# Transposed input tiles before the adaLN pairs, five projection chunks accumulated between them, and a packed down product for the decode rows

## What was changed

The input tiles are loaded first, scaled by their norm in place and transposed plainly into `xT`. The eight `w_ada` blocks (each now with its own buffer) follow in four pairs, a shift block with the scale block of the same columns. Each pair gives scale and shift of two slices of 128 input columns; VectorE applies them to `xT` with the columns on the partitions, ScalarE and then VectorE (even slices) and GpSimd (odd slices) make the high and the low part of the whole slice of 1088. Under the next pair TensorE adds these two slices to five open projection chunks in five PSUM banks. The three bias-row products, made after adaLN before, now come first, and the cache is transposed in block 2.

In the FFN's down product the low part of the decode rows lies right behind their high part, so both are one stationary block of 128 columns: a unit of the ninth tile takes four matmuls in place of six (it also takes in the low-low product), and its sums hold the two parts in different rows. After the last group two matmuls add them up, with the ninth tile put before the seventh and the eighth there.

```diff
+ADA_PAIRS = [(j, ADA_FIRST // 2 + j) for j in range(ADA_FIRST // 2)]
+
+FIRST_CHUNKS = [(0, 0), (0, 1), (0, 2), (1, 0), (1, 1)]
...
+def y_order(last):
+
+    return [0, 1, 2, 3, 4, 5, 8, 6, 7] if last else list(range(NT))
...
+        ahl = place("ahl", [128, 2, 2 * TOK], F32R, 186368)
+        ah, al = ahl[:, :, 0:TOK], ahl[:, :, TOK + DEC:2 * TOK]
...
             load_x(1)
-            for j in range(4):
-                load_ada(j)
+            sp.dma_start(tab[:, :], I["tab"]).then_inc(ld_tab, 16)
+            sp.dma_start(onehot[:, :], I["onehot"]).then_inc(ld_tab, 16)
+            for t in range(2, NT):
+                load_x(t)
+            load_w(0)
+            load_w(1)
+            for pair in ADA_PAIRS:
+                for j in pair:
+                    load_ada(j)
...
+            def turned_half(t):
+
+                key, r = ("x", t, 0), rows_of(t)
+                bank = t_wait_full(dve, key)
+                nc.vector.tensor_copy(xT[:, 0:4, 128 * t:128 * t + r],
+                                      bank[:, :].rearrange("p (j r) -> p j r", r=128)[:, :, 0:r]
+                                      ).then_inc(freed(key), 1)
...
+            def modulated(i):
+
+                k = 2 * i
+                dve.wait_ge(ada_cols, 2 * i + 2)
+                for part in range(2):
+                    m = 8 * part + k
+                    link(nc.vector.tensor_tensor(
+                        modT[:, m:m + 2, :], S[0][:, 256 + 2 * m:256 + 2 * m + 4].rearrange("p (j g) -> p j g", g=2),
+                        cols[:, 48 + m:50 + m].rearrange("p (j a) -> p j a", a=1).broadcast_to([128, 2, 2]), ALU.add))
+                link(nc.vector.scalar_tensor_tensor(
+                    out=scaleA[:, 0, k:k + 2, :], in0=modT[:, 8 + k:10 + k, :], scalar=1.0,
+                    in1=cols[:, 16 + k:18 + k].rearrange("p (j a) -> p j a", a=1).broadcast_to([128, 2, 2]),
+                    op0=ALU.add, op1=ALU.mult))
+                for kk in (k, k + 1):
+                    for g, rows in enumerate((slice(0, SEQ), slice(SEQ, TOK))):
+                        last = nc.vector.tensor_scalar(xT[:, kk, rows], xT[:, kk, rows], scaleA[:, 0, kk, g:g + 1],
+                                                       modT[:, kk, g:g + 1], ALU.mult, ALU.add)
+                    last.then_inc(x_modulated, 1)
+                low_x(nc.vector, k)
...
+                high_x(2 * i)
+                high_x(2 * i + 1)
+            for b, c in FIRST_CHUNKS:
+                chunk_evac(b, c)
+                if (b, c) == (0, 2):
+                    split_w(2)
...
+                        p = min(n, SEQ - c0)
+                        last = pool.tensor_tensor(al[:, slot, c0:c0 + p], hv[:, u % 2, 0:p],
+                                                  ah[:, slot, c0:c0 + p].bitcast(F32), ALU.subtract)
+                        if p < n:
+                            last = pool.tensor_tensor(ahl[:, slot, TOK:TOK + DEC], hv[:, u % 2, p:n],
+                                                      ah[:, slot, SEQ:TOK].bitcast(F32), ALU.subtract)
+                        last.then_inc(a_lo, 1)
...
+            def first_chunks(i, which):
+
+                for k in (2 * i, 2 * i + 1):
+                    pe.wait_ge(x_lo[k % 2], i + 1)
+                for b, c in which:
+                    for k in (2 * i, 2 * i + 1):
+                        chunk_rows(b, c, k)
...
+            for i, pair in enumerate(ADA_PAIRS):
+                for part, j in enumerate(pair):
+                    ada_products(j, 2 * i + part)
+                    if i:
+                        if i == 1 and part == 0:
+                            pe.wait_ge(w_lo, 2)
+                            pe.wait_ge(r_out, 3)
+                        first_chunks(i - 1, FIRST_CHUNKS[2:] if part else FIRST_CHUNKS[:2])
+                    ada_transposes(j, 2 * i + part)
+            first_chunks(len(ADA_PAIRS) - 1, FIRST_CHUNKS)
...
+                    if last_group and (t, half) == (7, 0):
+                        add_parts(18 * g + u - 2)
                     pe.wait_ge(y_added, 18 * g + u + 1)
                     for b in range(2):
-                        for p, (ap, wp) in enumerate(((ah, dh), (ah, dl), (al, dh))):
-                            last = pe.matmul(YB[u % 3][:, :], ap[:, b, y_cols(t)],
-                                             wp[:, b, 512 * half:512 * half + 512],
-                                             start=(b == 0 and p == 0), stop=(b == 1 and p == 2))
+                        if t < 8:
+                            parts = [(ah[:, b, 128 * t:128 * t + 128], dh), (ah[:, b, 128 * t:128 * t + 128], dl),
+                                     (al[:, b, 128 * t:128 * t + 128], dh)]
+                        else:
+                            parts = [(ahl[:, b, SEQ:TOK + DEC], dh), (ahl[:, b, SEQ:TOK + DEC], dl)]
+                        for p, (ap, wp) in enumerate(parts):
+                            last = pe.matmul(YB[u % 3][:, :], ap, wp[:, b, 512 * half:512 * half + 512],
+                                             start=(b == 0 and p == 0), stop=(b == 1 and p == len(parts) - 1))
                     last.then_inc(y_done, 1)
+
+            def add_parts(done):
+
+                pe.wait_ge(fold_made, 1)
+                pe.wait_ge(y_added, YBANKS + done)
+                for half in range(2):
+                    last = pe.matmul(S[1][0:DEC, 512 * half:512 * half + 512], fold[:, :],
+                                     yacc[:, 8, 512 * half:512 * half + 512], start=True, stop=True)
+                last.then_inc(y_folded, 1)
...
```

More of the change, by code:

```diff
@@ L271, in build @@
         adarow = place("adarow", [128, ADA_W], F32, 63488)
-        csil = then("csil", [128, KB, 32])
+        xT = place("xT", [128, KB, TOK], F32, 0)
+        xsq = place("xsq", [128, D], F32, 40960)
+        csil = place("csil", [128, KB, 32], F32, 64512)
         hTh = place("hTh", [128, KB, TOK], F32R, 65536)
@@ L277, in build @@
         wl = then("wl", [128, 2, KB, 128], F32R)
-        ada_more = place("ada_more", [128, 2, KB, ADA_W], F32, base[0] - 2 * 8 * KB * 128)
+        ada_first = [place(f"ada_first{j}", [128, KB, ADA_W], F32, (65536 if j < 4 else 100352) + 8 * TOK * (j % 4))
+                     for j in range(ADA_FIRST)]
+        base[0] = 159744
+        xin = place("xin", [128, NT, D], F32, 159744)
+        base[0] = 159744
         iqT = then("iqT", [128, 2, TOK])
         ikD = then("ikD", [128, KEYS])
-        late = base[0]
         qst = then("qst", [128, 2, TOK])
@@ L439, in build @@
         ld_cache = sem("ld_cache")
-        ld_ada = [sem(f"ld_ada{i}") for i in range(4)]
-        ld_x = [sem(f"ld_x{i}") for i in range(2)]
+        ld_ada = [sem(f"ld_ada{j}") for j in range(ADA_FIRST)]
+        ld_more = [sem(f"ld_more{i}") for i in range(2)]
+        ld_x = [sem(f"ld_x{t}") for t in range(NT)]
         ld_w = [sem(f"ld_w{i}") for i in range(2)]
@@ L457, in build @@
         pchain = sem("pchain")
-        hi_ready = sem("hi_ready")
-        lo_ready = [sem(f"lo_ready{i}") for i in range(2)]
+        x_hi = sem("x_hi")
+        x_lo = [sem(f"x_lo{i}") for i in range(2)]
         w_hi = sem("w_hi")
@@ L600, in load_ada @@
             def load_ada(j):
[L601 to L605, removed]
+                if j < ADA_FIRST:
+                    to, ready = ada_first[j][:, :, :], ld_ada[j]
+                else:
+                    to, ready = ada[:, j % 2, :, :], ld_more[j % 2]
+                    if ada_turn(j)[1]:
+                        sp.wait_ge(ada_used, ada_turn(j)[1] + 1)
+                sp.dma_start(to, I["w_ada"].rearrange("(k p) n -> p k n", p=128)
+                             [:, :, ADA_W * j:ADA_W * (j + 1)]).then_inc(ready, 16)
             def load_x(t):
-                if t >= 2:
-                    sp.wait_ge(xn_ready, t - 1)
                 src = I["x_p"][128 * t:128 * (t + 1), :] if t < 8 else I["x_s"]
-                sp.dma_start(xin[0:rows_of(t), t % 2, :], src).then_inc(ld_x[t % 2], 16)
+                sp.dma_start(xin[0:rows_of(t), t, :], src).then_inc(ld_x[t], 16)
             def load_w(b):
@@ L789, in _ @@
             sp.wait_ge(gu_done, 6 * FGROUPS)
-            for part, rows in enumerate((slice(0, 128), slice(64, 128))):
-                n = rows.stop - rows.start
-                sp.dma_start(gate2[rows, part, :], g_dram[16 + 8 * part:24 + 8 * part, :]
+            for part, n in enumerate((128, DEC)):
+                sp.dma_start(gate2[0:n, part, :], g_dram[16 + 8 * part:24 + 8 * part, :]
                              .rearrange("(a k) c -> a (k c)", a=1).broadcast_to([n, D])).then_inc(ld_gate2, 16)
@@ L831, in low_w @@
                                    wh[:, b % 2, :, 0:n].bitcast(F32), ALU.subtract).then_inc(w_lo, 1)
-            for t in range(3):
+            for t in range(NT):
                 pool.wait_ge(x_squared, t + 1)
                 rsqrt_mean(stat[0:rows_of(t), t:t + 1], D, rms_ready)
[L837 to L844, removed]
```

(171 more changed lines are left out.)

154 lines of the change are left out of this document (56 added, 98 removed).

## The program it belongs to

```python
mod = silu(c) @ w_ada + b_ada                      # 6 x 1024 columns, one row per group
sh1, sc1, ga1, sh2, sc2, ga2 = split(mod, 6)
h = rms_norm(x, g_pre_mix) * (1 + sc1) + sh1
z = h @ w_in                                       # 2628 columns: 21 blocks here
...
h = rms_norm(x, g_pre_ffn) * (1 + sc2) + sh2
g, u = split(h @ w_gate_up)
x = x + ga2 * rms_norm((silu(g) * u) @ w_down, g_post_ffn)
```

## The kernel as it stood

| what | before |
|---|---|
| time, median of 3 (lowest to highest) | 1698.48 us (1698.22 to 1698.94) |
| profiled execution, its span | 1697.77 us, 1696.0 us |
| TensorE busy in the span | 1549.6 us (91%) |
| VectorE, ScalarE, GpSimd busy | 756.1, 551.9, 418.7 us |
| TensorE busy in 0 to 20, 20 to 45, 45 to 67, 67 to 90 us | 7.5, 19.5, 11.0, 19.0 us |
| share of full clock granted there | 1.00, 1.00, 1.00, 0.85 |
| two successive 1 MB blocks of `w_ada` begin to be used at | 11.73 and 14.64 us |
| the four turning matmuls of one `w_ada` block | 1.01 us |

### Its profile

One profiled execution on the slowest core, in us unless ns is written; L12 is line 12 of the kernel. 1 busy time (PEld: TensorE's weight loads), 2 busy tenths in 40 slices (PEclk: granted clock), 3 DMA queues, 4 the chain that ended last, 5 costly groups with the idle time before them and its releaser, 6 DMA issues.

```text
span 1696.0 us, 24163 instructions
## 1 busy us (share of the span) xinstructions
PE 1549.6 (91%) x9163; PEld 1328.3 (78%) x9163; DVE 756.1 (45%) x1760; ACT 551.9 (33%) x1133; POOL 418.7 (25%) x343
## 2 busy tenths in 40 slices
PE   5699999995588888979999999999999999999996
PEld 2486899994345566647879899998999989999895
DVE  0603799996877777753430312303122130321305
ACT  1735322212366666662443212121111221112112
POOL 0511111110100000044556231332213222231315
PEclk9999999997599999969999999999999999999998
DMA  8310357623244444341343111112011011110006
GB/s 274 100 44 26 107 171 226 189 65 98 54 121 116 122 136 122 92 153 37 97 135 104 50 31 44 49 37 62 25 49 49 25 51 48 49 49 25 0 1 124
DMA packets 147336, 142.50 MB, mean 84 GB/s; under 512 B 11981, under 2 KB 129038, under 8 KB 147258
## 3 DMA queue, kind: packets, MB, share of 16 engines
q1 hardware_dynamic: 146026, 137.01, 27.3%
q0 software_dynamic: 1232, 4.46, 1.4%
HBM read 122.14 MB, written 19.29 MB: 83 GB/s over the span
## 4 chain that ended last, share of the span: by engine, by line
PE 80%; DVE 8%; issue 3%; ACT 3%; DMA 2%; POOL 2%; SPq 1%; DVEq 0%; POOLq 0%; ACTq 0%
PE S L1957 31%; PE PJ L1716 14%; PE T L1972 11%; PE PJ L1972 5%; PE S L1821 4%; DVE sc L1523 3%; PE S L1918 3%; PE PJ L1918 3%; PE T L1796 2%; PE PJ L1896 2%; DMA ada_more<-in_w_ada 1%; DVE scrap L1344 1%; PE S L1735 1%; PE S L1665 1%; ACT aT L1112 1%
## 5 line engine op out<-in xcount | busy, mean ns | idle before, releaser
L1957 PE MATMUL S<-h2h,gh 128*128 128x352 f32 (+1 forms) x1056 | 348.0, 330 | 7.5 <-POOL gl L891 4.0
L1957 PE MATMUL S<-h2h,gl 128*128 128x352 f32 (+1 forms) x1056 | 347.0, 329 | 0.0
L1957 PE MATMUL S<-h2l,gh 128*128 128x352 f32 (+1 forms) x1056 | 346.7, 328 | 0.0
L1628 DVE TENSOR_TENSOR hv<-sg,S 128x352 f32<-128x352 f32 (+1 forms) x66 | 35.0, 532 | 490.2 <-ACT sg L1256 478.1
L1957 PEld LDWEIGHTS S<-h2h,gh 128*128 128x128 f32 x1056 | 199.7, 189 | 8.4 <-issue 7.9
L1957 PEld LDWEIGHTS S<-h2l,gh 128*128 128x128 f32 x1056 | 200.5, 190 | 0.4
L1957 PEld LDWEIGHTS S<-h2h,gl 128*128 128x128 f32 x1056 | 199.5, 189 | 0.0
L1344 DVE TENSOR_SCALAR_CACHE_REDUCE scrap<-work,cand 128x384 uint8<-128x384 f32 (+6 forms) x217 | 180.1, 884 | 1.1
L1716 PE MATMUL PJ<-hTh,wh 128*128 128x352 f32 (+3 forms) x504 | 168.5, 334 | 0.0
L1716 PE MATMUL PJ<-hTl,wh 128*128 128x352 f32 (+3 forms) x504 | 165.7, 329 | 0.0
L1716 PE MATMUL PJ<-hTh,wl 128*128 128x352 f32 (+3 forms) x504 | 165.6, 329 | 0.0
(11 more groups left out here) (235 smaller groups left out, 2580.4 us busy)
## 6 DMA issues: line engine op xcount, KB each, us to landing
graw<-in_w_gu SPq DMA_DIRECT2D x44, 512.0 KB, 5.1
ada<-in_w_ada SPq DMA_DIRECT2D x20, 1024.0 KB, 7.5
draw<-in_w_down SPq DMA_DIRECT2D x22, 512.0 KB, 3.2
wraw<-in_w_in SPq DMA_DIRECT2D x20, 512.0 KB, 5.7
q_scratch<-qst SPq DMA_DIRECT2D x8, 544.0 KB, 2.9
xin<-in_x_p SPq DMA_DIRECT2D x8, 512.0 KB, 3.6
ada_more<-in_w_ada SPq DMA_DIRECT2D x4, 1024.0 KB, 12.0
owraw<-in_w_out SPq DMA_DIRECT2D x8, 512.0 KB, 5.0
```

Of the source, the lines that this page charges most:

```text
L1957: last = pe.matmul(S[u % 2][:, 512 * part:512 * part + n], wp[slot][:, k, 128 * part:128 * part + 128], hp[:, k, c0:c0 + n], start=(k == 0 ...
```

## On the chip

New time over old: 0.9970, so close to no change.

The kernel took 1693.47 us (median of 11, 1691.74 to 1696.23) against 1698.40 us before (median of 11, 1697.16 to 1700.42). The ratio is 0.9970 with a 95% interval of 0.9962 to 0.9977: 4.9 us faster. The profiled execution took 1693.8 us, its span is 1691.9 us (before 1696.0).

| stretch of the span, us | before | after | difference |
|---|---|---|---|
| nine projection chunks done | 116.6 | 114.3 | -2.3 |
| second chunk of block 3 begins | 123.44 | 126.60 | +3.2 |
| the 288 last projection matmuls begin | 348.26 | 349.77 | +1.5 |
| first chain piece of the FFN begins | 877.79 | 880.76 | +3.0 |
| from there to the last down product | 803.4 | 794.9 | -8.5 |

What follows compares the result with a forecast made beforehand. TensorE was taken to bound the FFN, and chains of short steps the start. FFN 8 us faster net, start level within 5 us: 1698.5 - 8 = 1690 us, 8 times in 10 between 1682 and 1699.

Steps and rivals of the forecast that it cites:

- The saving in the FFN: FFN down product: ninth tile loses four matmuls per group, 44 x 0.228 = 10 us less; folding returns about 2; net 8.
- The start: Input tiles, adaLN pairs and first projection chunks: expected to come out level with before, within 5 us.
- The chain that leaves TensorE waiting: After each later w_ada pair: VectorE, ScalarE and GpSimd steps of some 6.2 us, only 1.93 us covered by next products.
- A pair: Each later w_ada pair in the start: chain, 30 chunk matmuls, two turnings and second products, 15 to 16 us.
- Nine chunks: End of the start: chunk six, block 2 and cache end at 115 us, one or two earlier than before.
- The cache: Turning the cache after the adaLN pairs, beside chunk six and block 2: 3 us.
- The step that failed: Start: nine chunks done at 115 us, one or two early, with that gain taken back by half pace in the pairs.
- The half pace: Start: new waits invite near 0.29 us between matmuls in every pair, taking back the one or two us gained.
- The way to end slower: Start: TensorE at half pace through all pairs, 120 chunk matmuls at 0.29 instead of 0.166 us, about 20 us more: 1706 us.

## Afterwards

### Why the prediction was right, and which of its steps were not

The change made the kernel 4.9 us faster (1698.40 to 1693.47 us, ratio 0.9962 to 0.9977) because the FFN's down product needs 44 matmuls less. It made it no faster than that because the reordered start came out level and the end of the kernel got longer. 1690 us had been forecast, from a range of 1682 to 1699.

- **The saving in the FFN was right in mechanism and slightly too high.** Forecast: four matmuls fewer in each of 11 groups at 0.228 us, 10 us, less 2 us of folding, 8 net. Measured: 8.5 us less from the first FFN matmul to the last (803.4 to 794.9 us), folding included at 1.88 us, and 1.4 us more behind it, for which the forecast had no term: the ninth tile's sums must be folded before they can be squared and scaled, so no output leaves for 4.5 us and the DMA engines still have the last outputs to carry when the other engines are done. Net 7.1 us. With the FFN part alone the stretch was 811.2 us against 818.2 us, and the kernel took 1693.04 us (1689.5 to 1694.8).
- **The start was forecast level within 5 us, and is.** With the new start alone the kernel took 1699.47 us against 1698.76 us, ratio 0.9996 to 1.0014. The chain that leaves TensorE waiting was forecast at 6.2 us after each pair; the trace shows 6.61 us of idleness in the one pair where nothing covers it. A pair was forecast at 15 to 16 us; the three took 16.3, 15.1 and 16.0. Nine chunks were forecast done at 115 us; it was 114.3.
- **That these times fit is in part luck.** The forecast of a pair had 5 us for 30 chunk matmuls at full pace, 1.9 us for the second products and 2 us for two turnings (four small matmuls each). In the first such pair the chunks took 7.0 us, since 12 of them ran at half pace, the products 1.7 us and the turnings 1.0 us together; in the second 6.8, 1.0 and 0.7 us. The prices of products and turnings had been read off the kernel before, where TensorE ran at the low level there: sixteen products took 1.93 us, as they do at a granted 0.50 in the kernel after (38.56 us), and 1.07 us at 1.00 (54.86 us). The cache had been given 3 us of TensorE's time in block 2 and took 0.9 us between the chunks. The errors cancelled.
- **The step that failed is where the gain would go.** The forecast added up to nine chunks one or two microseconds early at full pace, and let the half pace in the pairs take that back. The half pace was there, and at 114.3 us the kernel was ahead all the same (116.6 us in the trace before, 114.9 us in that of the FFN part alone). It was lost behind that, at the cache, which the forecast counted only as time of TensorE: its six evacuations, 2.3 us, stand in ScalarE's queue ahead of the copies that block 3's transposes wait for. TensorE idles 2.2 us, falls to the 1.2 GHz level, and takes 6.23 us for a chunk of 4.04 us, so that block 3's second chunk begins 3.2 us later than before. With only the cache's turn moved to the last long wait of the adaLN pairs the kernel took 1687.8 us: 5.7 us of the change's value were lost at this one place.
- **The half pace was foreseen but mis-sized.** It had been put down as taking back a gain of one or two microseconds. With matmuls of no use in the waits, so that the clock stayed at 2.4 GHz from the second pair's work on, the kernel took 1683.5 us, 10 us less than with the change. 8.0 us of these were won by the time the last projection matmuls began, and are the low clock that follows the waits; 2.1 us were won in attention, from a cause that no run isolates.
- **The way to end slower was half true.** TensorE at half pace through all pairs had been priced at 1706 us; its own terms, 20 us more in the start and 8 less in the FFN, add up to about 1710. TensorE ran the first 9 to 12 chunk matmuls behind each wait at half pace, 3.5 to 3.9 us instead of 2.0, and then recovered within the pair.
- **The remaining difference lies in attention.** The change doesn't touch it, and the profiled execution lost 1.5 us there. VectorE operations of 0.28 us lasted 2.35 us beside GpSimd three times, and once in the traces of the kernel before, of either part alone and of both variants of the full change. The attention of those two variants is the same as that of the full change, so this comes and goes with the phases of the two engines. It is not all of the scatter: with the cache moved, the stretch from the last projection matmuls to the FFN took 530.6 us with one such collision, against 529.5 us before and 531.0 us with three.

The main cause of the outcome is thus the down product: 7.1 us less from the first FFN matmul to the end, in every kernel that has it (811.1 us; 811.2 with it alone; 811.3 and 810.9 in the two variants of the full change) against 818.2 and 818.0 us in those that don't.

### What to carry to other kernels

Look at a reordering not only for what it puts under a wait, but for what it puts ahead of the next hand-over in another engine's queue: 2.3 us of harmless copies cost 5.7 us here, since TensorE idled behind them and then ran at half clock. When TensorE must wait for a chain of short steps, put work into the gap that it has to do anyway, or, failing that, work of no use: a kernel of 1693 us took 10 us less with it, 8 of them won where the work was put. When a price is read off a trace, look at which clock it was paid: the products here cost 1.93 us at one level and 1.07 us at the other. And where an operand has fewer rows than the array takes, pack a second term of the same sum beside it; count the folding and the outputs that wait for it, about 3 of the 10 us here.

### What was not expected of the hardware

In the kernel before, the stretch of 69 to 71 us has a granted clock of 1.00, yet its chunk matmuls start 0.29 us apart, as they do at 0.50 from 80 to 85 us. The trace holds no record of the clock for that time: its first one is a rise to 1.00 at about 71.3 us, just where the distance falls from 0.29 to 0.16 us, and the views print 1.00 ahead of it. In the kernel after the first record is a rise at about 21.9 us; eight turning matmuls of an input tile take 1.97 us ahead of it (13.80 us) and 1.06 us behind it (23.92 us). So the 1.00 that the table of the kernel before has for 0 to 67 us is not a measured clock. The products there take 1.93 us, which is the pace of the 1.2 GHz level, so TensorE most likely ran at that level for all of its adaLN stage.

A VectorE operation of 64 x 128 elements grew from 0.28 to 2.35 us, to end within 0.1 us of a GpSimd operation that had started 0.06 us ahead of it (739.26 to 741.59 us, and 739.32 to 741.67 us). The Trainium skill, page "SBUF — State Buffer", section "SBUF: two separate sides", tells of one pair of ports that VectorE and GpSimd share, which the first of them holds for the whole of its instruction while the other is blocked. On VectorE's side that holds for operations in a two-port mode or with two inputs in SBUF. The trace agrees with it: the small operation was not slowed in proportion, it waited for the other's end. So does the kernel before, beside a GpSimd operation of 737.77 to 740.11 us: a VectorE operation with two inputs in SBUF that began at 738.38 us, on 64 x 1 elements, ended at 740.13 us, while one that reads PSUM (0.48 us, at 737.78) and a reciprocal with one input (0.15 us, at 738.19) were not held up.
